# Gate weights of experts 2 to 31 in transfers of 4 MB, and residual rows that stay in SBUF

## The diff under test

The `XX` place goes; eight places are left, and `X` stays where it is, so neither the copy to `x_keep` nor its reload is there. The four gate chunks of each expert from 2 on are loaded by two transfers of 4 MB, 32 KB a partition, each into two places that lie side by side; it waits until both are free, and a product of either half waits for the whole. Experts 0 and 1 and all down chunks still go by 2 MB. The eight first loads and the two spare parts are followed by expert 0's last down chunk, which takes the place of its first gate chunk.

```diff
--- before.py
+++ after.py
@@ -28,7 +28,7 @@
 SLOTS = 6
 WIN, BLK = 128, 64
 WINDOWS = -(-T // WIN)
-RING = 9
+RING = 8
 SKIP = 1 << 22
 PADA, PADB = CA - 1, CB - 1
 EXTA = PADA + SEQ + NS * (PADA + LS)
@@ -60,8 +60,7 @@
     return 16 * (n // SLOTS + 1)
 
 
-LATE = SLOTS + 2
-PLACES = [(NMIX + i) % SLOTS for i in range(4)] + [SLOTS, SLOTS + 1] + [(NMIX + i) % SLOTS for i in (4, 5)] + [LATE]
+PLACES = [(NMIX + i) % SLOTS for i in range(4)] + [SLOTS, SLOTS + 1] + [(NMIX + i) % SLOTS for i in (4, 5)]
 
 
 BONUS = AT[(0, 3)]
@@ -69,9 +68,35 @@
 TURN = {m: i for i, m in enumerate(RINGED)}
 
 
+PAIRS = [(0, 1), (6, 7), (2, 3), (4, 5)]
+PLACE = PLACES + PLACES[:1] + [PAIRS[i // 2 % 4][i % 2] for i in range(len(RINGED) - RING - 1)]
+
+
+def leads(m):
+
+    e, c = STREAM[m]
+    return e >= 2 and c in (0, 2)
+
+
+def leader(m):
+
+    e, c = STREAM[m]
+    return AT[(e, c - 1)] if e >= 2 and c in (1, 3) else m
+
+
 def moe_slot(m):
 
-    return PLACES[TURN[m] % RING]
+    return PLACE[TURN[m]]
+
+
+def before_it(i):
+
+    return next((j for j in range(i - 1, -1, -1) if PLACE[j] == PLACE[i]), None)
+
+
+def loads_of(s, upto):
+
+    return sum(p == s and leader(m) == m for p, m in zip(PLACE[:upto], RINGED))
 
 
 def consumed(m):
@@ -86,10 +111,10 @@
 
 def moe_arrived(m, v):
 
+    m = leader(m)
     s = moe_slot(m)
     mixer = -(-(NMIX - s) // SLOTS) if s < SLOTS else 0
-    turns = len(range(TURN[m] % RING, len(RINGED), RING))
-    return 16 * (mixer + turns * v + TURN[m] // RING + 1)
+    return 16 * (mixer + loads_of(s, len(RINGED)) * v + loads_of(s, TURN[m]) + 1)
 
 
 def build(nc, a, o):
...
@@ -279,7 +304,6 @@
 
 
     h_rows = nc.dram_tensor("h_rows", (T, D), F32, kind="Internal").ap()
-    x_keep = nc.dram_tensor("x_keep", (T, D), F32, kind="Internal").ap()
     y_rows = nc.dram_tensor("y_rows", (TOPK * T, D), F32, kind="Internal").ap()
     y_half = y_rows.rearrange("r (h c) -> (r h) c", h=2)
 
@@ -299,8 +323,6 @@
         return ring[:, slot_of(n), :].rearrange("p (k n) -> p k n", k=k)
 
     def room(s):
-        if s == LATE:
-            return XX[:, 0:4, :].rearrange("p a b -> p (a b)")
         return ring[:, s, :] if s < SLOTS else ring_low[:, s - SLOTS, :]
 
     def moe_ring(m, k):
@@ -315,8 +337,13 @@
             return PS[:, 6 + half, :].rearrange("p (k t) -> p k t", k=4)
         return PS[:, 2 + half, 0:256].rearrange("p (k t) -> p k t", k=4)
 
+    def two_rooms(m):
+        s = moe_slot(m)
+        both = ring[:, s:s + 2, :] if s < SLOTS else ring_low[:, s - SLOTS:s - SLOTS + 2, :]
+        return both.rearrange("p s n -> p (s n)").rearrange("p (k n) -> p k n", k=4)
+
     def moe_loaded(m):
-        s = moe_slot(m)
+        s = moe_slot(leader(m))
         return loaded[s] if s < SLOTS else low_in[s - SLOTS]
 
     def yr(r):
@@ -324,7 +351,6 @@
         return moe_ring(m, 4)[:, 0:TT, :]
 
     normfin = moe_ring(AT[(NE - 1, 0)], 4)[:, TT, :]
-    XR = room(PLACES[len(RINGED) % RING]).rearrange("p (t n) -> p t n", t=4)
 
     block = ctx.enter_context(nc.Block())
 
@@ -389,6 +415,8 @@
 
         def expert_chunk(m):
             e, c = STREAM[m]
+            if leads(m):
+                return sp.dma_start(two_rooms(m), wgu[e, :, 2 * c:2 * c + 4, :])
             if c < 4:
                 return sp.dma_start(moe_ring(m, 2), wgu[e, :, 2 * c:2 * c + 2, :])
             return sp.dma_start(moe_ring(m, 4), wdn[e, c - 4])
@@ -402,24 +430,26 @@
 
         for i in range(RING):
             m = RINGED[i]
-            if moe_slot(m) == LATE:
-                bonus_part(0).then_inc(bonus_in, 16)
-                sp.wait_ge(logits_done, TT)
-                bonus_part(1).then_inc(bonus_in, 16)
-                sp.wait_ge(x_kept, 48)
-                sp.wait_ge(h_out, 48)
-                sp.wait_ge(main["xt_turned"], 1)
-            elif moe_slot(m) < SLOTS:
+            if moe_slot(m) < SLOTS:
                 sp.wait_ge(*used_up[CHUNKS[NMIX - SLOTS + (i if i < 4 else i - 2)]])
             else:
                 sp.wait_ge(y_done, 24)
                 sp.wait_ge(merged_ready, 16)
             expert_chunk(m).then_inc(moe_loaded(m), 16)
-
+        bonus_part(0).then_inc(bonus_in, 16)
+        sp.wait_ge(logits_done, TT)
+        bonus_part(1).then_inc(bonus_in, 16)
+
+
+        def await_places(v, i):
+            for j in (i, i + 1) if leads(RINGED[i]) else (i,):
+                if before_it(j) is not None:
+                    free(v, RINGED[before_it(j)])
 
         for i in range(RING, len(RINGED)):
-            free(0, RINGED[i - RING])
-            expert_chunk(RINGED[i]).then_inc(moe_loaded(RINGED[i]), 16)
+            if leader(RINGED[i]) == RINGED[i]:
+                await_places(0, i)
+                expert_chunk(RINGED[i]).then_inc(moe_loaded(RINGED[i]), 16)
 
 
         sp.wait_ge(main["gu_done"], NE)
...
@@ -444,9 +474,6 @@
                 sp.nop()
             sp.nop()
         sp.nop()
-        sp.wait_ge(main["dn_done"], NE - 2)
-        sp.dma_start(XR[:, 0:2, :], x_keep[0:2 * P, :].rearrange("(t p) d -> p t d", p=P)).then_inc(x_back, 16)
-        sp.dma_start(XR[0:ROWS[2], 2, :], x_keep[2 * P:T, :]).then_inc(x_back, 16)
         sp.dma_start(normfin, a["norm_final"].partition_broadcast(P)).then_inc(fin_in, 16)
         for r in range(TOPK):
             sp.wait_ge(main["scattered"], 32 * (NE - TOPK + r + 1))
@@ -753,7 +780,6 @@
         def keep_rows(tt):
             rows = h_rows[tt * P:tt * P + ROWS[tt], :]
             act.dma_start(rows, XN[0:ROWS[tt], tt, :]).then_inc(h_out, 16)
-            act.dma_start(x_keep[tt * P:tt * P + ROWS[tt], :], X[0:ROWS[tt], tt, :]).then_inc(x_kept, 16)
 
         def norm(tt):
             r = ROWS[tt]
...
@@ -1206,7 +1232,7 @@
             r = ROWS[tt]
             dve.wait_ge(bd_done, tt + 1)
             for h in range(2):
-                x = XR[0:r, tt, h * 512:(h + 1) * 512]
+                x = X[0:r, tt, h * 512:(h + 1) * 512]
                 src = PS[:, 2 * tt + h, :] if tt < 2 else PS[64 * h:64 * h + r, 6, :]
                 last = nc.vector.tensor_tensor(x, src, x, ALU.add)
             last.then_inc(bd_added, 1)
@@ -1229,7 +1255,6 @@
             dve.nop()
         dve.nop()
 
-        dve.wait_ge(x_back, 32)
         for r in range(TOPK):
             j = TOPK - 1 - r
             if r == TOPK - 1:
@@ -1243,14 +1268,14 @@
                     dve.wait_ge(bd_added, tt + 1)
                 elif r:
                     dve.wait_ge(summed, (r - 1) * TT + tt + 1)
-                nc.vector.scalar_tensor_tensor(XR[0:n, tt, :], yr(r)[0:n, tt, :], gates[0:n, tt, j:j + 1], XR[0:n, tt, :],
+                nc.vector.scalar_tensor_tensor(X[0:n, tt, :], yr(r)[0:n, tt, :], gates[0:n, tt, j:j + 1], X[0:n, tt, :],
                                                ALU.mult, ALU.add).then_inc(summed, 1)
         dve.wait_ge(fin_in, 16)
         for tt in range(TT):
             r = ROWS[tt]
             dve.wait_ge(ffn_sq, 7 + tt + 1)
             link(nc.vector.reciprocal(rstd[0:r, tt:tt + 1], ss[0:r, tt:tt + 1]))
-            nc.vector.scalar_tensor_tensor(final[0:r, tt, :], XR[0:r, tt, :], rstd[0:r, tt:tt + 1], normfin[0:r, :],
+            nc.vector.scalar_tensor_tensor(final[0:r, tt, :], X[0:r, tt, :], rstd[0:r, tt:tt + 1], normfin[0:r, :],
                                            ALU.mult, ALU.mult).then_inc(fin_out, 1)
 
 
```

More of the change, by code:

```diff
@@ L266, in program @@
     nffn_in, bias_in, h_out = (sem(s) for s in ("nffn_in", "bias_in", "h_out"))
-    gates_ready, summed, x_kept, x_back = (sem(s) for s in ("gates_ready", "summed", "x_kept", "x_back"))
+    gates_ready, summed = (sem(s) for s in ("gates_ready", "summed"))
     bdn_in, dense_ready, gt_done, gt_ready, bd_done, bd_added = (
@@ L434, in over_stream @@
             for i, m in enumerate(RINGED):
-                if i >= RING:
-                    free(w, RINGED[i - RING])
-                expert_chunk(m).then_inc(moe_loaded(m), 16)
+                if leader(m) == m:
+                    await_places(w, i)
+                    expert_chunk(m).then_inc(moe_loaded(m), 16)
             sp.wait_ge(main["scattered"], 32 * NE * (w + 1))
@@ L857, in _ @@
             act.wait_ge(summed, (TOPK - 1) * TT + tt + 1)
-            link(nc.scalar.activation(gbuf[0:r].rearrange("p a b -> p (a b)"), XR[0:r, tt, :], ACT.Square,
+            link(nc.scalar.activation(gbuf[0:r].rearrange("p a b -> p (a b)"), X[0:r, tt, :], ACT.Square,
                                       accum_out=ss[0:r, tt:tt + 1]))
```

## The program it belongs to

```python
h = rmsnorm(x) @ w_in ...                       # mixer block
x = x + merged @ w_o
h = rmsnorm(x)
top_v, top_e = lax.top_k(h @ w_router + b_router, 4)
gate = softmax(top_v)
for e in range(32):                             # rows sent to expert e
    gt, up = split(xe @ w_gu[e] + b_gu[e])      # w_gu[e]: 1024 x 2048
    gt = minimum(gt, 7.0); up = clip(up, -7.0, 7.0)
    act = gt * sigmoid(1.702 * gt) * (up + 1.0)
    out_e = act @ w_dn[e] + b_dn[e]             # w_dn[e]: 1024 x 1024
x = x + sum over the 4 chosen of gate * out_e
y = rmsnorm(x)
```

## Where the time went without the edit

| | before |
|---|---|
| time, median of 3 runs | 1383.0 us (1382.86 to 1383.53) |
| time of the profiled execution | 1383.35 us |
| its span in the profile | 1381.6 us |
| PE busy | 1266.5 us, 92% |
| DMA queue q1 (the weights) | 464.60 MB, 81.4% of 16 engines' span |
| HBM read, written | 479.83 MB, 22.35 MB |
| chain that ended last | PE 72%, DMA 24% |
| loads of w_gu into `ring`, issue to landing | 28.5 us median, 95 of them |

### One profiled run, no edit

One profiled execution on the slowest core, in us unless ns is written; L12 is line 12 of the kernel. 1 busy time (PEld: TensorE's weight loads), 2 busy tenths in 40 slices (PEclk: granted clock), 3 DMA queues, 4 the chain that ended last, 5 costly groups with the idle time before them and its releaser, 6 DMA issues.

```text
span 1381.6 us, 14346 instructions
## 1 busy us (share of the span) xinstructions
PE 1266.5 (92%) x5887; PEld 573.7 (42%) x5887; DVE 450.1 (33%) x799; ACT 238.4 (17%) x343; POOL 114.4 (8%) x140
## 2 busy tenths in 40 slices
PE   6999999999999999999999999999987787777871
PEld 4665777666463333333333333333332222222220
DVE  1699221211264242222222224222242222233216
ACT  3202343320112120111111111101121111111101
POOL 0110100000000100101000000101001000000100
PEclk9999999999999999999999999999999999999996
DMA  9613623452789999999999999999999999999995
GB/s 336 242 61 115 248 89 128 177 218 87 304 344 386 423 425 426 425 426 425 425 424 427 428 424 426 425 427 424 424 426 424 426 424 425 426 426 425 427 384 167
DMA packets 63365, 480.86 MB, mean 348 GB/s; under 512 B 11831, under 2 KB 11959, under 8 KB 38569
## 3 DMA queue, kind: packets, MB, share of 16 engines
q1 hardware_dynamic: 51327, 464.60, 81.4%
q0 software_dynamic: 9584, 10.37, 2.1%
q10 hardware_dynamic: 2362, 4.56, 0.9%
HBM read 479.83 MB, written 22.35 MB: 363 GB/s over the span
## 4 chain that ended last, share of the span: by engine, by line
PE 72%; DMA 24%; DVE 1%; issue 1%; ACT 1%; SPq 0%; POOLq 0%; DVEq 0%
PE PS L1684 28%; PE PS L1319 15%; PE PS L1715 14%; DMA arena<-in_w_dn 9%; DMA arena<-in_w_gu 9%; PE PS L1265 4%; PE PS L1504 4%; DMA ring<-in_w_gu 3%; PE PS L1547 3%; PE PS L1343 2%; DMA arena<-y_rows 2%; DMA ring<-in_w_in 1%; DMA arena<-h_rows,arena 1%; PE PS L1590 0%; DVE ring L1246 0%
## 5 line engine op out<-in xcount | busy, mean ns | idle before, releaser
L1684 PE MATMUL PS<-ring,arena 128*64 128x512 f32 x1840 | 410.2, 597 | 33.0 <-DMA ring<-in_w_gu 28.1
L1180 DVE TENSOR_TENSOR arena<-PS,XX 128x1024 f32<-128x1024 f32 x32 | 39.2, 1225 | 657.2 <-PE PS L1684 657.2
L1684 PEld LDWEIGHTS PS<-ring,arena 128*64 128x64 f32 x1840 | 127.4, 137 | 290.8 <-issue 290.7
L1319 PE MATMUL PS<-arena,ring 128*128 128x320 f32 x768 | 216.9, 439 | 2.9 <-DMA ring<-in_w_in 2.9
L1319 PEld LDWEIGHTS PS<-arena,ring 128*128 128x128 f32 x768 | 146.3, 193 | 63.4 <-issue 7.6
L1715 PE MATMUL PS<-ring,arena 128*64 128x512 f32 x656 | 148.4, 602 | 10.8 <-DMA ring<-in_w_dn 8.5
L809 ACT ACTIVATE arena<-arena 128x1024 f32<-128x1024 f32 x32 | 33.8, 1057 | 625.6 <-DVE arena L1183 625.6
L522 POOL DMA_INDIRECT y_rows<-arena x64 | 63.9, 998 | 826.4 <-ACT arena L800 816.6
L1684 PE MATMUL PS<-arena 128*64 128x512 f32 x432 | 96.0, 594 | 10.8 <-DMA arena<-in_w_gu 10.8
L1715 PE MATMUL PS<-arena 128*64 128x512 f32 x384 | 85.4, 595 | 5.0 <-DMA arena<-in_w_dn 4.8
L1265 PEld LDWEIGHTS PS<-ident,arena 128*128 128x128 f32 (+4 forms) x596 | 64.3, 141 | 57.5 <-issue 48.0
(11 more groups left out here) (192 smaller groups left out, 754.5 us busy)
## 6 DMA issues: line engine op xcount, KB each, us to landing
ring<-in_w_gu SPq DMA_DIRECT2D x95, 2048.0 KB, 28.5
ring<-in_w_dn SPq DMA_DIRECT2D x33, 2048.0 KB, 31.1
arena<-in_w_gu SPq DMA_DIRECT2D x22, 2048.0 KB, 28.8
arena<-in_w_dn SPq DMA_DIRECT2D x20, 2048.0 KB, 27.9
ring<-in_w_in SPq DMA_DIRECT2D x12, 2048.0 KB, 12.9
XX<-in_w_dn SPq DMA_DIRECT2D x11, 2048.0 KB, 31.5
XX<-in_w_gu SPq DMA_DIRECT2D x10, 2048.0 KB, 29.6
ring<-in_w_mem_kv SPq DMA_DIRECT2D x2, 2048.0 KB, 20.2
```

Source lines behind the costliest of these rows:

```text
L1180: nc.vector.tensor_tensor(gbuf[:], PS[:, 0:2, :], g_bias, ALU.add).then_inc(main["g_added"], 1)
L1319: last = mm(PS[:, j % 2, 0:T], w[:, k, m * P:(m + 1) * P], hT[:, k, :], start=k == 0, stop=k == KT - 1)
L1684: last = mm(PS[64 * h:64 * h + 64, 2 * g + b, :], tokens[:, k, :], (spare[kk] if m == BONUS else moe_ring(m, 2)[:, kk]) [:, g * D + h * 51 ...
```

## Timing with the edit

The kernel now needs 0.62% more time.

| | before | after |
|---|---|---|
| median | 1382.93 us (8 runs) | 1390.7 us (8 runs, 1387.68 to 1399.11) |
| ratio to before, 95% interval | | 1.0062 [1.0047, 1.0077] |
| span of the profiled execution | 1381.6 us | 1397.4 us |
| packets, HBM read, written | 63365, 479.83, 22.35 MB | 54005, 478.52, 21.04 MB |
| PE busy | 1266.5 us | 1289.0 us |

The kernel became slower by 0.62%, 8 us. The profile of after stems from its longest run, 1399.11 us. TensorE's granted clock was 0.50 from 395 to 405 us in it, which is the lower of its two levels, 1.2 GHz, and expert 0's products began 5.1 us later than before (406.28 against 401.17).

The account below looks back on a forecast made before the run. The prediction took the DMA transfers, busy without a gap from 550 us at 426 GB/s, to set the end. It summed 1383 + 11 (start gap) - 3 (reload) - 4 (larger packets) = 1387 us, range 1377 to 1397.

Parts of the forecast that it names:

- The side: Whole kernel: slower by over 0.2%, chance 0.50; within 0.2%, 0.22; faster by over 0.2%, 0.28.
- The gap at the start: While experts 0 and 1 work, to about 438 us: DMA engines idle, about three loads fewer landed, +14 us.
- the gather of expert 1's rows: Ahead of expert 1: with engines idle its 12.16 us should shrink, expert 1 about 3 us earlier, leaving +11.
- The count behind it: At 404.86 us: five loads, 10.5 MB, feed the engines until about 426 before the change; only one load leaves after.
- The reload of the residual: At the end, ahead of the last rows: 1.31 MB no longer reloaded, 3 us gained at 426 GB/s.
- The larger packets: Weight stream, 252 MB: doubled packet size, at about 9 ns fixed a packet, saves 0.7% of 591 us, 4 us.
- The rival that was named: Gate loads: 4 MB transfers also save a per-transfer cost, rate up 2.5%, 15 us instead of 4, 1376 us; no separate chance.
- The step that failed: Stream after the start: a wait for a pair of places is unlikely because products lag less; no time was added.

## Looking back

### Why the forecast held, and which step of it failed

The forecast was slower by 4 us, 1387 us with a range of 1377 to 1397. Measured were 1390.7 us against 1382.93, slower by 0.62% or 8 us. The side was right, at a chance of 0.50 that had been given to it, and the size was half of what came.

**The main cause** is that the gate weights come in pairs, which costs 1.0%, some 13 us, and outweighs what the rest of the change gains. With eight places, the residual rows kept in SBUF and every load of 2 MB in plain turn, the kernel took 0.9964 of the time before; with the pairs, 1.0062. The 1.0% has three parts. The order of places that makes neighbours of them: 0.4% (the same order with single loads, ratio 1.0005). The wait for both places before either half is sent: 0.2%, within the intervals (1.0024). The arrival of 4 MB as one, net of its higher rate: 0.4% (from 1.0024 to 1.0062, and 1.0067 when measured again). The first and the last of the three are clear of the noise. Of the first, some 5 to 6 us, the traces show 2 to 4 us at the start, and where the rest of it goes stays open.

**The gap at the start** was put at 14 us, less 3 because the gather of expert 1's rows would be faster. By 445 us the changed kernel had moved 3.8 MB of weights less than before, 9 us at 426 GB/s. The mechanism was right: fewer loads can leave while expert 0 is at work, and the second pair waits for expert 1's chunks. The count behind it was not. It assumed that five loads leave at about 404.86 us in the kernel before; the queue sent them at 403.76, 404.86, 411.41, 414.84 and only the fifth at 428.40, behind the gap. In the changed kernel one leaves at 404.97 and the first pair at 414.99. The second pair was sent at 432.55 us, where the forecast had 436.3, because expert 1 came sooner: the gather left the chain, and expert 1's first products began at 420.77 instead of 423.19, 2.4 us where 3 were forecast.

**The reload of the residual** was put at 3 us. From the last gate weights' landing to the end it is 54.4 us instead of 57.6: 3.2 us. With single loads and no reload it was 53.6 us.

**The larger packets** were put at 4 us, from a fixed 9 ns a packet. The stream ran at 428 GB/s instead of 425 to 426 from 540 us on, about 0.5%; over the 800 us in which it is not interrupted that is 4 us. The Trainium skill, "DMA: Bandwidth & Descriptors", section "Where 436 GB/s comes from", puts the limit of the sixteen ports at 435 GB/s. By that limit, as an estimate, no more than 2.1% over 426 can be had from any size of transfer; the trace agrees so far as no window of 200 us or more shows over 428. The lower limit of about 358 GB/s that the Trainium skill names in the same section for transfers between HBM and SBUF is not what this one core shows: it drew 425 to 428. The rival that was named, a gain of 2.5%, did not come.

**The step that failed** is the sentence that later a wait of the stream for a pair of places is unlikely, because the products then lag less; the sum had no term for it. The transfers stood idle for 6.4 us between 740 and 800 us. The lag of the stream was counted and the lag of TensorE was not. A product of either half now waits for 4 MB, so TensorE waited 9.35 us between 445 and 540 us where it had not waited at all, and two blocks of 32 products at a lower clock took 8.78 us instead of 7.09, 3.4 us more. Its start on expert 1, 2.4 us earlier, makes up for a part. It is then busy without a break to 1000 us and carries the delay along: the two-block products that began at 738.99 us before begin at 748.38. The next pair can be sent only when the second of two places is free, after 13.88 us of such products, and the queue was empty by then. The loads of weights around it, from the timeline of the issuing queue, changed kernel (the profile of its run of 1389.23 us):

```profile
740.53 7.19 SPq L422 DMA_DIRECT2D ring<-in_w_dn  x2
762.35 0.33 SPq L419 DMA_DIRECT2D arena<-in_w_gu  x1
```

Nothing was sent between 747.7 and 762.35 us. With both places awaited but each half arriving by itself, TensorE was at 741.38 us and the gap was 1.1 us; 2.5 us of TensorE's lead there come from an earlier start of the experts in that profile, which moves the stream as well. With 4 MB loads from expert 4 on, TensorE was at 742.63 us, but the stream was 6.6 us further ahead at 445 us than in the changed kernel, and the gap was 7.3 us. So the gap follows the lag of TensorE behind the stream, and the late arrival, with the lower clock behind it, makes most of it. That the gap also needs the wait for both places is argued and not shown: a load of 4 MB can't be sent without it.

The terms of the stream as measured, 9 + 6.4 - 4, give 11 us where its end moved by 9.1; the missing 2 us may be the rounding of rates to 1 GB/s, which over 900 us is that much. The range held because it was wide enough for a term that had been left out; that is luck and not a working of the forecast.

The Trainium skill ("Perfetto Trace Analysis", section "DMA Optimizations") has both sides: larger transfers use the bandwidth better, and splitting one may let some of its parts start sooner and, where the DMA engines are generally idle, end the whole task sooner. Here the split paid although the engines were hardly ever idle (DMA share 1.01 from 445 to 740 us), through the earlier arrival of the first half: two loads of 2 MB behind the same wait were 0.4% faster than one of 4 MB, although the stream ran at 425 to 426 GB/s with them and at 428 with pairs.

Not tried: the residual rows kept in SBUF with nothing else changed, which the ninth place on top of them forbids, so the shares of the lost place and of the kept residual in the 0.9964 are not separated by a run.

### What to carry to other kernels

A larger load is three changes in one: its packets, the room that must be free before it is sent, and the data that must have landed before its first use. Price them one by one; here the first gave 0.5% of the rate and the others took more. In a stream that ends last, look for the stretch where the consumer is busy without a break while the transfers have the least margin: a delay of the consumer ahead of it comes out as idle transfers inside it. Where the consumer waits for the stream anyway, the large load is free: from expert 20 on alone it was part of a kernel at 0.9980 of the time before, and the same kernel with no large load was at 1.0005.

### What the runs showed of the hardware

A stream of weights whose bytes came for two thirds in rows of 32 KB a partition and for one third in rows of 16 KB ran at 428 GB/s on one core, one of 16 KB rows alone at 425 to 426, and rows of 2 KB at 387. The forecast had worked out 9 ns fixed a packet from the last two, and by that estimate the first would be 428, as measured.

TensorE's granted clock fell after the longer waits. Between 1000 and 1300 us it was 0.99 with single loads and 0.91 with pairs, with TensorE busy 252.52 us instead of 241.76 for about the same products. In that stretch of the changed kernel (the profile of its run of 1389.23 us) every wait of 3.29 to 5.00 us was followed by slower products (32 of them in 8.59 us or more, 64 in 16.95), and after each wait of 1.71 us or less 32 took 7.09 us. No sharp rule comes of it: between 445 and 540 us, 32 products took 8.78 us after waits of 2.12 and of 2.63 us, while 64 products after a wait of 3.40 us took 13.95 us, full speed, and in the profile of the run of 1399.11 us the same 64 took 16.73 us after 3.39 us.

The Trainium skill, "TensorE: Matmul & The Clock Gate", section "HAM oscillation — how this bites in real kernels", tells of a kernel in which the wait for the next slice of weights brings the clock down again for every slice. The trace agrees where pairs are waited for (0.91 from 1000 to 1300 us); from 540 to 1000 us TensorE never waited and its clock was 1.00. The lower clock cost time only before 540 us, where it added to TensorE's lag; after 1000 us the stream sets the end.
